# Token-major query, key and value projection with rotary positions on VectorE, in a hybrid decoder block on eight cores

## The chip, the cores and the metric

One Trainium2 chip, all 8 cores. Each core has TensorE (PE, matmuls into PSUM; its weight loads are listed as PEld), VectorE (DVE), ScalarE (ACT), GpSimd (POOL) and SyncE (SP), each with its own instruction queue in order, and 16 DMA engines. The metric is device time in microseconds (us) of the slowest core. The cores work on separate tokens and exchange nothing.

## The reference

Input x is (2, 8192, 1024) float32. One block:

```python
h = rms_norm(x, norm_gain[l])
proj = h @ w_in[l]                                   # 1024 x 4352
pool_u, pool_z, q, k, v, attn_z, gate_logits = jnp.split(proj, SPLIT_POINTS, axis=-1)
pooled = causal_multiscale_pool(pool_u)              # trailing windows 2/4/8/16, mean - token
pooled = einsum('bsgc,gcd->bsgd', pooled, pool_w[l]) * pool_scale[l]
pool_branch = (pooled * silu(pool_z)) @ w_branch_pool[l]
q = apply_rope(q.reshape(B, S, 8, 64), cos, sin)     # [t1*cos - t2*sin, t2*cos + t1*sin]
k = apply_rope(k.reshape(B, S, 2, 64), cos, sin)
o = sliding_window_gqa_with_sinks(q, k, v.reshape(B, S, 2, 64), attn_sinks[l])   # window 128
attn_branch = (o * silu(attn_z)) @ w_branch_attn[l]
gates = sigmoid(gate_logits).reshape(B, S, 2, D_MODEL)
x = x + (gates[:, :, 0] * pool_branch + gates[:, :, 1] * attn_branch) @ w_out[l]
return rms_norm(x, final_gain)
```

Eight query heads and two key/value heads of 64. Each block of 128 queries sees its own and the previous block of keys.

## The kernel before

Each core takes 2048 tokens of one sequence, in four groups s = 0 to 3 of W = 512 tokens (four tiles of 128), and 128 tokens ahead of them (the halo) for keys, values and pooling history. Matmuls are bf16, except the rotations of the rotary positions, which are fp32. All weights are loaded once by GpSimd's queue with a cast to bf16: keys/values, pooling, queries, attention gate z, pooling weights, pooling gate; after the first projections the rest.

A group passes through these stages. They are Python generators, and each `yield` ends a step:

- `stage_a1` (a): loads x, takes the root mean square (`norm_sq`: sum of squares on ScalarE, then two small GpSimd operations, L303 and L306), scales into xs on ScalarE (`norm_cp`), transposes on TensorE (`norm_pe`, eight 128x128 blocks, L334) and evicts to hT with the gain on VectorE (L337). Values are projected token-major (`v_part`, L384, 128 columns at a time), keys channel-major (`fm_chunk`, L349: eight matmuls of 512 tokens).
- `stage_a2`: four channel-major query chunks, and the first pooling chunk (`pool_a`). Each chunk of keys or queries is rotated: ScalarE copies it from PSUM to fp32 (L358), one fp32 matmul with the permutation rm swaps the halves (L366), VectorE multiplies by sine (L368) and cosine (L371) and adds into bf16 (L373). Two buffer pairs alternate, (qkf, t2) and (pA, pB); the second is also the pooling's. cos and sin tables of a group are loaded by SP at the start of the group.
- `stage_b` (b): per tile, scores for the two key/value heads (L430), exp on ScalarE (L434), mask on VectorE (L440), P times V (L450), normalising with z on VectorE (L457 to L466), transposing back (L477); in between a pooling chunk (`pool_a`, its window sums on GpSimd, L496 and L502; `pool_b` with L525 to L534).
- `stage_m` (m): for eight chunks of output channels both gates (L349), both branch projections (L666, L671), merged on VectorE and GpSimd (L674, L678, L682).
- `stage_o` (o): per tile two halves of the output projection (L710, eight matmuls each), after the second the residual add on VectorE (L720) and the sum of squares (L301) with L303 and L306; in the next step, after the first half of the next tile, the final scaling on VectorE (L693) and the store from GpSimd's queue (L699).

There is one instruction stream per engine, in the order in which the Python program issues the work. `drive` sets that order: it takes one step from each of its generators in turn. The sequence is a1(0) and a2(0); b(0) with a1(1), a2(1) joining once b(0) has its last scores (qT is one buffer); then for s = 0, 1: b(s+1) with m(s), then a1(s+2), a2(s+2) with o(s); b(3) with m(2), o(2); m(3); o(3). A "pf" step starts the loads and squares of a later a1. `Sched.op` derives waits from buffer reads and writes; a VectorE or ScalarE instruction waits in its queue and all behind it wait too.

PSUM has eight banks. `alloc1` gives out single banks, 4 to 7 first; `alloc2` pairs, the longest free of (0, 1) and (2, 3) first. A released bank is reused at once in program order, and its next writer waits for its last reader.

Of the kernel before, what the change touches and what calls it, by code (L numbers as in the profile page):

```python
# [101 lines left out]
def build_program(debug_taps=()):  # L102
    nc = bass.Bass("TRN2", target_bir_lowering=False)
# [29 lines left out]
    with es:  # L133
# [738 lines left out]
```

How the kernel before makes its waits and increments, by code:

```python
        def replay(eng, name):  # L775
            for fn, wl, key, inc in S.streams[name]:
                for k, v in wl:
                    eng.wait_ge(sems[k], v)
                if fn is not None:
                    fn(eng).then_inc(sems[key], inc)
```

## Time and profile before

| | |
|---|---|
| runs of the kernel, us | 498.89, 501.15, 526.73; median 501.15 |
| span of the profiled execution, us | 498.1 (slowest core; the cores 494.2 to 498.1) |
| TensorE busy | 425.2 us, 85% |
| VectorE busy | 248.7 us, 50% |
| ScalarE busy | 176.8 us, 35% |
| GpSimd busy | 141.3 us, 28% |
| chain that ended last | TensorE 70%, DMA 10%, VectorE 7% |

The profile gives the span, not the whole time of its execution; the lowest run lies 0.8 us above it. Busy time counts instructions in execution; matmuls overlap and their ends are modelled, so the distance from the start of one chain to the start of the next tells more than its listed length. "Idle before" in brackets is the time in which an engine had nothing in execution before an instruction, with what released it. The chain that ended last is followed back from the last instruction.

### The profile page before, as it was taken

The numbers are of one execution on the slowest core, as the hardware profiler recorded it, in microseconds if no ns is written. First come the engines' busy times: TensorE is split into PE (matmuls) and PEld (weight loads), VectorE is DVE, ScalarE is ACT, GpSimd is POOL, SyncE is SP. The second block draws the span as 40 slices with busy tenths as digits, with TensorE's granted clock in tenths as the row PEclk, the third lists the DMA queues.
The fourth block names the chain that finished last, engine by engine and source line by source line (L and its number), as shares of the span: only waits on it lengthen the run. The fifth ranks groups of instructions, "written<-read, shape, count | busy, mean of one in ns | idle before, by whom it ended". The sixth has DMA issues, their size and how long they took to land.

```text
span 498.1 us, 7123 instructions; the slowest of 8 cores (494.2 to 498.1 us)
## 1 busy us (share of the span) xinstructions
PE 425.2 (85%) x2322; PEld 196.1 (39%) x2322; DVE 248.7 (50%) x351; ACT 176.8 (35%) x283; POOL 141.3 (28%) x202
## 2 busy tenths in 40 slices
PE   0086789879999998999999989999999877999840
PEld 0062344333444444444444444444444333444320
DVE  1041666766566626584666446654544454322233
ACT  2431555523473325323654243332433222212010
POOL 5200342511355222222345232214142511232121
PEclk9997899999999999999999999999999997999895
DMA  8999499998031000541040002420000014200042
GB/s 169 243 228 200 64 180 178 164 170 153 1 118 52 2 0 2 185 160 37 2 170 0 2 0 94 161 86 0 1 1 2 2 70 182 86 0 1 0 154 100
DMA packets 18772, 42.57 MB, mean 85 GB/s; under 512 B 1328, under 2 KB 7088, under 8 KB 18736
## 3 DMA queue, kind: packets, MB, share of 16 engines
q0 software_dynamic: 11824, 21.63, 22.1%
q1 hardware_dynamic: 6912, 20.49, 12.7%
q8 instruction: 19, 0.31, 0.3%
q14 instruction: 17, 0.14, 0.1%
HBM read 46.97 MB, written 8.39 MB: 111 GB/s over the span
## 4 chain that ended last, share of the span: by engine, by line
PE 70%; DMA 10%; DVE 7%; issue 5%; POOL 4%; ACT 2%; DVEq 0%; ACTq 0%; POOLq 0%; SPq 0%
PE ps L349 38%; DMA sb_w_in<-w_in_l 8%; PE ps L710 8%; PE ps L666 6%; PE ps L671 6%; PE ps L395 4%; PE ps L430 3%; PE ps L366 3%; PE ps L450 1%; DMA sb_ro<-x_c 1%; DMA out_c<-sb_ro 1%; DVE sb_ro L693 1%; POOL sb_mT L682 1%; PE ps L532 1%; DVE sb_qkf L371 1%
## 5 line engine op out<-in xcount | busy, mean ns | idle before, releaser
L349 PE MATMUL ps<-sb_hT,sb_w_in 128*128 128x512 bf16 (+1 forms) x968 | 220.5, 377 | 4.0 <-DMA sb_w_in<-w_in_l 4.0
L349 PEld LDWEIGHTS ps<-sb_hT,sb_w_in 128*128 128x128 bf16 x968 | 90.9, 99 | 115.6 <-issue 21.3
L682 POOL TENSOR_TENSOR sb_mT<-sb_sg 128x512 bf16<-128x512 f32 x32 | 42.6, 1330 | 140.2 <-DVE sb_sg L678 108.0
L710 PE MATMUL ps<-sb_w_out,sb_mT 128*128 128x512 bf16 x256 | 63.0, 399 | 8.9 <-POOL sb_mT L682 3.7
L674 DVE SCALAR_TENSOR_TENSOR sb_sg<-sb_sg,ps 128x512 f32<-128x512 f32 x32 | 21.9, 683 | 48.9 <-PE ps L666 48.9
L655 ACT ACTIVATE sb_sg<-ps 128x512 f32<-128x512 f32 x32 | 19.1, 596 | 73.4 <-POOL sb_mT L682 44.7
L440 DVE TENSOR_TENSOR sb_PT<-sb_PT,sb_msk 128x1024 bf16<-128x1024 bf16 x32 | 26.7, 833 | 34.4 <-ACT sb_PT L434 34.3
L301 ACT ACTIVATE sb_sg<-sb_ro 128x1024 bf16<-128x1024 f32 x16 | 16.9, 1057 | 71.6 <-DVE sb_ro L720 65.8
L710 PEld LDWEIGHTS ps<-sb_w_out,sb_mT 128*128 128x128 bf16 x256 | 25.4, 102 | 41.2 <-issue 17.7
L434 ACT ACTIVATE sb_PT<-ps 128x1024 bf16<-128x1024 f32 x32 | 32.6, 1020 | 13.2 <-PE ps L430 13.1
L303 POOL TENSOR_SCALAR sb_st<-sb_st 128x1 f32<-128x1 f32 x33 | 6.6, 199 | 103.9 <-ACT sb_sg L301 56.4
L693 DVE SCALAR_TENSOR_TENSOR sb_ro<-sb_ro,sb_st,sb_fg 128x1024 f32<-128x1024 f32 x16 | 20.5, 1283 | 28.4 <-POOL sb_st L306 27.0
L334 PE MATMUL ps<-sb_idb,sb_xs 128*128 128x128 bf16 x136 | 12.1, 245 | 26.1 <-ACT sb_xs L324 25.9
L666 PE MATMUL ps<-sb_gpT,sb_w_bp 128*128 128x512 bf16 x128 | 32.9, 379 | 0.0
L671 PE MATMUL ps<-sb_goT,sb_w_ba 128*128 128x512 bf16 x128 | 32.8, 379 | 0.0
L395 PE MATMUL ps<-sb_w_in,sb_hT 128*128 128x512 bf16 x128 | 30.4, 380 | 0.0
L337 DVE TENSOR_TENSOR sb_hT<-ps,sb_cst 128x1024 bf16<-128x1024 bf16 x17 | 20.3, 1219 | 19.5 <-PE ps L334 14.9
L720 DVE SCALAR_TENSOR_TENSOR sb_ro<-ps,sb_ro 128x1024 f32<-128x1024 f32 x16 | 19.5, 1222 | 20.1 <-PE ps L710 12.4
L660 ACT ACTIVATE sb_sg<-ps 128x512 f32<-128x512 f32 x32 | 19.1, 597 | 26.9 <-PE ps L349 20.3
L678 DVE SCALAR_TENSOR_TENSOR sb_sg<-sb_sg,ps 128x512 f32<-128x512 f32 x32 | 21.9, 684 | 3.2 <-PE ps L671 1.9
L489 ACT ACTIVATE sb_pu<-ps 128x512 f32<-128x512 f32 x16 | 9.5, 595 | 34.9 <-PE ps L349 29.1
L334 PEld LDWEIGHTS ps<-sb_idb,sb_xs 128*128 128x128 bf16 x136 | 9.6, 109 | 30.5 <-issue 29.7
(80 smaller groups left out, 460.0 us busy)
## 6 DMA issues: line engine op xcount, KB each, us to landing
sb_ro<-x_c SPq DMA_DIRECT2D x20, 512.0 KB, 3.7
out_c<-sb_ro POOLq DMA_DIRECT2D x16, 512.0 KB, 3.0
sb_xa<-x_c SPq DMA_DIRECT2D x12, 512.0 KB, 5.4
sb_w_in<-w_in_l POOLq DMA_DIRECT2D x4, 1024.0 KB, 42.4
sb_w_in<-w_in_l POOLq DMA_DIRECT2D x2, 2048.0 KB, 37.8
sb_w_out<-w_out_l POOLq DMA_DIRECT2D x1, 2048.0 KB, 55.6
sb_cs<-cosT SPq DMA_DIRECT2D x4, 256.0 KB, 4.4
sb_sn<-sinT SPq DMA_DIRECT2D x4, 256.0 KB, 4.8
```

Source lines behind the costliest of these rows:

```text
L334: op("pe", lambda e, kc=kc: e.transpose(out=tp[:, kc * 128:(kc + 1) * 128], in_=xs[xsi][:, kc * 128:(kc + 1) * 128], identity=idb[:, :]), ...
L349: op("pe", lambda e, kc=kc: e.matmul(bank(bk, n), lhsT=w_in[:, kc, c0:c0 + 128], rhs=hT[hi][:, kc, 0:n], start=(kc == 0), stop=(kc == 7)), ...
L395: op("pe", lambda e, kc=kc: e.matmul(bank(bz), lhsT=hT[hi][:, kc, t * 128:(t + 1) * 128], rhs=w_in[:, kc, C_Z:C_Z + 512], start=(kc == 0), ...
L434: op("act", lambda e: e.activation(out=PT[pti][:, :, :, :].rearrange("p a j q -> p (a j q)"), in_=S2, func=AF.Exp, scale=0.125), reads=[b_ ...
L440: op("dve", lambda e: e.tensor_tensor(out=PT[pti][:, :, :, :], in0=PT[pti][:, :, :, :], in1=mpair, op=ALU.mult), reads=[b_PT[pti], b_msk], ...
L666: op("pe", lambda e, kc=kc, bp=bp, oc=oc: e.matmul(bank(bp), lhsT=w_bp[:, kc, oc * 128:(oc + 1) * 128], rhs=gpT[hi][:, kc, :], start=(kc = ...
L671: op("pe", lambda e, kc=kc, ba=ba, oc=oc: e.matmul(bank(ba), lhsT=w_ba[:, kc, oc * 128:(oc + 1) * 128], rhs=goT[hi][:, kc, :], start=(kc = ...
L674: op("dve", lambda e, bp=bp: e.scalar_tensor_tensor(out=sg0[:, :], in0=sg0[:, :], scalar=1.0, in1=bank(bp), op0=ALU.add, op1=ALU.mult), re ...
L678: op("dve", lambda e, ba=ba: e.scalar_tensor_tensor(out=sg1[:, :], in0=sg1[:, :], scalar=1.0, in1=bank(ba), op0=ALU.add, op1=ALU.mult), re ...
L682: op("pool", lambda e, oc=oc: e.tensor_tensor(out=mT[:, oc, :], in0=sg0[:, :], in1=sg1[:, :], op=ALU.add), reads=[b_sg0, b_sg1], writes=[b ...
L693: op("dve", lambda e: e.scalar_tensor_tensor(out=ro[ri][:, :], in0=ro[ri][:, :], scalar=st[:, i:i + 1], in1=fg[:, :], op0=ALU.mult, op1=AL ...
L710: op("pe", lambda e, kc=kc, half=half, yb=yb, t=t: e.matmul(bank(yb + half), lhsT=mT[:, kc, t * 128:(t + 1) * 128], rhs=w_out[:, kc, half ...
```

## The change

Queries, keys and values of a tile are projected in one go, token-major: tokens on partitions, 512 query columns into one PSUM bank and 128 key plus 128 value columns into the next (`qkv_mm`). VectorE multiplies the 640 query and key columns from PSUM by cosine and, with the halves of each head read in swapped order, by sine with sign, copies the values, and adds the two products into bf16 (`qr`, two buffers). `qkv_tr` transposes the five 128x128 blocks in bf16 on TensorE, and ScalarE copies them to qT and kT. It is issued one tile after its `qkv_mm`. The fp32 rotations, `rope_copy`, `rope_rest`, `v_part` and the four query chunks of `stage_a2` go, and `stage_a2` holds the first pooling chunk alone. qT has two buffers, and scores wait for their tile's part. cos and sin for all 17 tiles are loaded at the start, ahead of the first x tiles, and the four loads of each later on go. The scratch for DMA descriptors is halved, from the default 16384 bytes per partition.

```diff
-    nc = bass.Bass("TRN2", target_bir_lowering=False)
+    nc = bass.Bass("TRN2", target_bir_lowering=False, dynamic_dma_scratch_size=8192)
...
-        load(rm[:, :], idr_d[:, 128:256], [b_rm])
-        load(qkf[:, 0:128], idr_d[:, 0:128], [b_qkf])
-        load(t2[:, 0:512], msk_d[:, :], [b_t2])
-        load(csh[:, :], cos_d[:, 0:128], [b_csh])
-        load(snh[:, :], sin_d[:, 0:128], [b_snh])
+        load(qa[:, 0:128], idr_d[:, :], [b_qa])
+        load(qb[:, 0:512], msk_d[:, :], [b_qb])
+        load(cosb[:, :, :], cos_d[:, :, :], [b_cos])
+        load(sinb[:, :, :], sin_d[:, :, :], [b_sin])
...
+        def qkv_mm(gt, hi, t, halo=False):
+            qi = cnt["qr"] % 2
+            cnt["qr"] += 1
+            sl = gt % 9
+            b0 = alloc2()
+            hs = hT[hi]
+            c0 = t * 128
+            if not halo:
+                for kc in range(8):
+                    op("pe", lambda e, kc=kc: e.matmul(bank(b0), lhsT=hs[:, kc, c0:c0 + 128],
+                                                       rhs=w_in[:, kc, C_Q:C_Q + 512], start=(kc == 0), stop=(kc == 7)),
+                       reads=[b_w["q"], b_hT[hi][t]], writes=[b_bank[b0]])
+            for kc in range(8):
+                op("pe", lambda e, kc=kc: e.matmul(bank(b0 + 1, 256), lhsT=hs[:, kc, c0:c0 + 128],
+                                                   rhs=w_in[:, kc, C_K:C_K + 256], start=(kc == 0), stop=(kc == 7)),
+                   reads=[b_w["k"], b_w["v"], b_hT[hi][t]], writes=[b_bank[b0 + 1]])
+            lo = 512 if halo else 0
+            nh = (640 - lo) // 64
+            src = ps[:, b0 * 512 + lo:b0 * 512 + 640]
+            bks = [b_bank[b0 + 1]] if halo else [b_bank[b0], b_bank[b0 + 1]]
+            op("dve", lambda e: e.tensor_tensor(out=qa[:, lo:640].rearrange("p (h d) -> p h d", d=32),
+                                                in0=src.rearrange("p (h d) -> p h d", d=32),
+                                                in1=cosb[:, gt, :].unsqueeze(1).to_broadcast([128, 2 * nh, 32]), op=ALU.mult),
+               reads=bks + [b_cos], writes=[b_qa])
+            op("dve", lambda e: e.tensor_tensor(
+                out=qb[:, lo:640].rearrange("p (h a d) -> p h a d", a=2, d=32),
+                in0=src.rearrange("p (h a d) -> p h a d", a=2, d=32)[:, :, ::-1, :],
+                in1=sinb[:, gt, :].rearrange("p (a d) -> p a d", a=2).unsqueeze(1).to_broadcast([128, nh, 2, 32]),
+                op=ALU.mult),
+               reads=bks + [b_sin], writes=[b_qb])
+            op("dve", lambda e: e.tensor_copy(out=vA[:, sl, :, 0:64],
+                                              in_=bank(b0 + 1)[:, 128:256].rearrange("p (g d) -> p g d", g=2)),
+               reads=[b_bank[b0 + 1], b_vones], writes=[b_vA[sl]])
+            op("dve", lambda e: e.tensor_tensor(out=qr[qi][:, lo:640], in0=qa[:, lo:640], in1=qb[:, lo:640], op=ALU.add),
+               reads=[b_qa, b_qb], writes=[b_qr[qi]])
+            rel(b0, b0 + 1)
+            return gt, hi, t, qi, halo
+
+        def qkv_tr(gt, hi, t, qi, halo):
+            sl = gt % 9
+            bk = alloc1()
+            tp = bank_bf(bk)
+            for c in range(4 if halo else 0, 5):
+                op("pe", lambda e, c=c: e.transpose(out=tp[:, c * 128:(c + 1) * 128],
+                                                    in_=qr[qi][:, c * 128:(c + 1) * 128], identity=idb[:, :]),
+                   reads=[b_qr[qi], b_idb], writes=[b_bank[bk]])
+            if not halo:
+                op("act", lambda e: e.activation(out=qT[hi][:, :, t * 128:(t + 1) * 128],
+                                                 in_=tp[:, 0:512].rearrange("p (c q) -> p c q", c=4), func=AF.Copy),
+                   reads=[b_bank[bk]], writes=[b_qT[hi][t]])
+            op("act", lambda e: e.activation(out=kT[:, sl * 128:(sl + 1) * 128], in_=tp[:, 512:640], func=AF.Copy),
+               reads=[b_bank[bk]], writes=[b_kT[sl]])
             rel(bk)
...
         def halo_proj():
-            bk = fm_chunk(C_K, "k", 1, 128)
-            rope_chunk(bk, 128, kT[:, 0:128], [b_kT[0]], (csh, snh, b_csh, b_snh), slot=1)
-            v_part(0, 1, 0)
+            qkv_tr(*qkv_mm(0, 1, 0, halo=True))
...
+            pq = None
+            if s == 0:
+                pn = None
+                for t in range(4):
+                    norm_pe(t % 2, hi, t)
+                    if t + 2 < 4:
+                        norm_cp(*pend[t])
+                    yield
+                halo_proj()
+                yield
             for t in range(4):
...
+                if s > 0:
+                    norm_pe(t % 2, hi, t)
+                    if t + 2 < 4:
+                        norm_cp(*(pend[t] if head else sq(t + 2)))
+                    yield
+                cur = qkv_mm(gt0 + t, hi, t)
+                yield ("pf" if (s == 0 and t == 1) else None)
+                if pq is not None:
+                    qkv_tr(*pq)
+                pq = cur
                 yield
...
+            qkv_tr(*pq)
             yield
...
         def stage_a2(s):
...
-            pool_a(s, 0, hi)()
+            pool_a(s, 0, s % 2)()
             yield
```

## Rows read from the trace of the kernel before

**Rows 1.** Busy time by stage: b(0)+a(1), b(1)+m(0), a(2)+o(0), a(3)+o(1).

```profile
core 6: us, PE busy (x) PEld busy (x) DVE busy (x) ACT busy (x) POOL busy (x), PEclk, DMA share, GB/s
...
61.73:116.74 55.01, 47.65 (x311) 22.81 (x310) 38.59 (x67) 23.25 (x35) 17.88 (x23) 1.00 1.03 171
116.74:186.26 69.52, 69.52 (x381) 30.68 (x380) 38.51 (x57) 30.39 (x46) 23.95 (x29) 1.00 0.16 47
186.26:221.73 35.47, 32.75 (x187) 16.24 (x186) 23.31 (x27) 12.51 (x23) 8.61 (x17) 1.00 0.30 112
...
291.47:326.67 35.20, 32.76 (x188) 16.24 (x187) 23.32 (x27) 12.51 (x23) 8.57 (x17) 1.00 0.26 97
```

**Rows 2.** Groups by line and shape: count, busy us, mean ns, idle before.

```profile
L337 DVE TENSOR_TENSOR sb_hT<-ps,sb_cst 128x1024 bf16<-128x1024 bf16 x17 | 20.3, 1219 | 19.5 <-PE ps L334 14.9 <-PE ps L384 4.5
...
L368 DVE TENSOR_TENSOR sb_t<-ps,sb_sn 128x512 f32<-128x512 f32 x12 | 8.2, 687 | 9.0 <-PE ps L366 8.4 <-PE ps L477 0.5
...
L366 PE MATMUL ps<-sb_qkf,sb_rm x24: 592/592/1061, 38.2 to 324.5; 128*128 128x512 f32 x24
L366 PE MATMUL ps<-sb_pA,sb_rm x18: 275/592/667, 30.7 to 323.0; 128*128 128x512 f32 x16, 128*128 128x128 f32 x2
```

**Rows 3.** TensorE in order of time, a(2)+o(0): start us, length us, what, idle.

```profile
186.26 1.06 PE L334 MATMUL ps<-sb_idb,sb_xs 128*128 128x128 bf16 x16
188.50 0.61 PE L384 MATMUL ps<-sb_w_in,sb_hT 128*128 128x128 bf16 x8 [1.18 <-DVE sb_hT L337]
188.94 1.89 PE L710 MATMUL ps<-sb_w_out,sb_mT 128*128 128x512 bf16 x8
...
215.02 1.02 PE L366 MATMUL ps<-sb_qkf,sb_rm 128*128 128x512 f32 x2
215.88 1.89 PE L349 MATMUL ps<-sb_hT,sb_w_in 128*128 128x512 bf16 x8
217.61 1.02 PE L366 MATMUL ps<-sb_pA,sb_rm 128*128 128x512 f32 x2
```

**Rows 4.** VectorE in order of time, a(2)+o(0).

```profile
187.14 2.35 DVE L337 TENSOR_TENSOR sb_hT<-ps,sb_cst 128x1024 bf16<-128x1024 bf16 x2
...
199.39 1.23 DVE L720 SCALAR_TENSOR_TENSOR sb_ro<-ps,sb_ro 128x1024 f32<-128x1024 f32 x1 [0.33 <-PE ps L710]
203.16 1.29 DVE L693 SCALAR_TENSOR_TENSOR sb_ro<-sb_ro,sb_st,sb_fg 128x1024 f32<-128x1024 f32 x1 [2.54 <-POOL sb_st L306]
204.36 0.68 DVE L368 TENSOR_TENSOR sb_t<-ps,sb_sn 128x512 f32<-128x512 f32 x1
204.96 0.68 DVE L371 TENSOR_TENSOR sb_qkf<-sb_qkf,sb_cs 128x512 f32<-128x512 f32 x1
```

**Rows 5.** TensorE after idle stretches, in order of time.

```profile
56.52 1.15 PE L366 MATMUL ps<-sb_pA,sb_rm 128*128 128x512 f32 x2 [2.54 <-ACT sb_pA L358]
...
59.16 2.72 PE L349 MATMUL ps<-sb_hT,sb_w_in 128*128 128x512 bf16 x8
61.73 1.46 PE L395 MATMUL ps<-sb_w_in,sb_hT 128*128 128x512 bf16 x6
...
103.11 0.38 PE L532 MATMUL ps<-sb_pooled,sb_pw 128*128 128x512 bf16 x1 [2.77 <-DVE sb_pooled L518]
...
413.47 6.45 PE L710 MATMUL ps<-sb_w_out,sb_mT 128*128 128x512 bf16 x16 [3.11 <-DVE sb_den L457]
```

**Rows 6.** TensorE, 58 to 60 us: length, busy us (instructions), granted clock, DMA share, GB/s.

```profile
58.00:60.00 2.00, 2.00 (x4) 0.50 0.00 0
```

**Rows 7.** Line L462: durations min/median/max ns, first and last start.

```profile
L462 DVE TENSOR_TENSOR sb_sz<-sb_sz,sb_rden x16: 691/1441/1812, 75.6 to 413.8; 128x512 f32<-128x512 f32 x16
```

**Rows 8.** TensorE in the head, in order of time.

```profile
35.03 1.89 PE L349 MATMUL ps<-sb_hT,sb_w_in 128*128 128x512 bf16 x8
...
43.27 5.53 PE L349 MATMUL ps<-sb_hT,sb_w_in 128*128 128x512 bf16 x16 [4.01 <-DMA sb_w_in<-w_in_l]
```

**Rows 9.** The page, 40 slices of 12.5 us: what the DMA engines moved.

```profile
GB/s 169 243 228 200 64 180 178 164 170 153 1 118 52 2 0 2 185 160 37 2 170 0 2 0 94 161 86 0 1 1 2 2 70 182 86 0 1 0 154 100
```

More of the change, by code:

```diff
@@ L19 @@
 NS = T // W
+NT = T // 128 + 1
 IN_COLS = 4352
@@ L376, in rope_chunk @@
-        def rope_chunk(bk, n, dst_ap, dst_bufs, tabs=None, slot=0):
-            rope_copy(bk, n, slot)
-            rope_rest(n, dst_ap, dst_bufs, tabs, slot)
-        def v_part(gt, hi, t):
-            sl = gt % 9
-            bv = alloc1()
-            for kc in range(8):
-                op("pe", lambda e, kc=kc: e.matmul(bank(bv, 128), lhsT=hT[hi][:, kc, t * 128:(t + 1) * 128],
-                                                   rhs=w_in[:, kc, C_V:C_V + 128], start=(kc == 0), stop=(kc == 7)),
-                   reads=[b_w["v"], b_hT[hi][t]], writes=[b_bank[bv]])
-            op("act", lambda e: e.activation(out=vA[:, sl, :, 0:64],
-                                             in_=bank(bv, 128).rearrange("p (g d) -> p g d", g=2), func=AF.Copy),
-               reads=[b_bank[bv], b_vones], writes=[b_vA[sl]])
-            rel(bv)
+        def qkv_mm(gt, hi, t, halo=False):
[35 more added lines that the diff above has]
+            return gt, hi, t, qi, halo
@@ L560, in stage_a1 @@
             yield
-            load(cs[:, :], cos_d[:, 128 + s * W:128 + (s + 1) * W], [b_cs])
-            load(sn[:, :], sin_d[:, 128 + s * W:128 + (s + 1) * W], [b_sn])
-            for t in range(4):
-                norm_pe(t % 2, hi, t)
-                pn = None
-                if t + 2 < 4:
-                    pn = pend[t] if head else sq(t + 2)
-                if s > 0 and 0 < t < 3:
-                    v_part(gt0 + t - 1, hi, t - 1)
-                if pn is not None:
-                    norm_cp(*pn)
-                yield
@@ L588, in stage_a1 @@
+            qkv_tr(*pq)
             yield
         def stage_a2(s):
-            hi = s % 2
-            prev = None
-            for c in range(4):
-                bk = fm_chunk(C_Q + c * 128, "q", hi, W)
-                rope_copy(bk, W, (c + 1) % 2)
-                if prev is not None:
-                    rope_rest(W, prev[0], prev[1], slot=prev[2])
-                prev = (qT[:, c, :], [b_qT[c]], (c + 1) % 2)
-                yield ("pf" if (s == 0 and c == 1) else None)
-            rope_rest(W, prev[0], prev[1], slot=prev[2])
@@ L820, in _host_layout @@
     }
-    idr = np.zeros((128, 256), f32)
-    idr[:, 0:128] = np.eye(128, dtype=f32)
-    for a in range(128):
-        idr[a, 128 + (a + 32 if a % 64 < 32 else a - 32)] = 1.0
-    shared["idr"] = idr
+    shared["idr"] = np.eye(128, dtype=f32)
     sidx, tidx = np.meshgrid(np.arange(128), np.arange(128), indexing="ij")
```

77 lines of the change are left out of this document (21 added, 56 removed).

## The prediction

> **What bounds the kernel now.** I read the stretches first, one per stage. While attention of one block row runs with the gates of another (116.74 to 186.26), TensorE is busy for the whole 69.52 us: only TensorE work taken away could help there, and the change takes none from it. Idle TensorE time stands where projections run: 7.36 us of 55.01 in b(0)+a(1), 2.72 of 35.47 and 2.44 of 35.20 in the two stages a(s+2)+o(s) [rows 1]. A busy second isn't a full one (ends are modelled), so I then went through the order of the instructions, start to start. A chain of eight 512-column matmuls takes 1.73 us (215.88 to 217.61), a rotation in fp32 0.86 us (215.02 to 215.88), sixteen transposes 1.06, so five about 0.3 [rows 3]. Last I read VectorE in the same stage, to see what stands in its queue in what order: an output tile's final scaling (L693) starts 2.54 us after the residual add before it (L720) has ended, since ScalarE's sum of squares and GpSimd's power lie between; VectorE does nothing in that time and everything issued later waits behind [rows 4]. Before the change that costs TensorE little: the four hT evictions are issued early, and query chunks wait for nothing that VectorE makes.
>
> **TensorE's work.** Gone are 20 rotations of 512 columns and a short one: 42 records, 592 ns each at the median group [rows 2], 20 x 0.86 = 17.2 us start to start. Added are 16 x 5 transposes, 16 x 0.3 = 4.8 us. Queries are the same columns in another order, and keys with values cost the same: before 1.73 for keys plus 4 x 0.44 for values per stage (188.50 to 188.94) [rows 3], after 4 x 8 matmuls of 256, half of 1.73 each, 4 x 0.87. So TensorE loses 12.4 us of work, 3.1 per stage.
>
> **VectorE's work.** Per tile two multiplies of 640 from PSUM, a value copy of 128, an add of 640. The 512 form lasts 687 ns [rows 2]; at L337's rate (1219 ns for 1024, so 1.04 ns per element) 640 last 0.82. Independent ones start 0.60 apart for 512 (204.36, 204.96) [rows 4], so 0.74 for 640, 0.21 for 128. From the first to the end of the add 2.5 us, the next may start after 2.44; four tiles 10 us, where before five chunks of three took 10.3. ScalarE's load falls a little. Nothing in the trace reads PSUM with two 32-element halves swapped; lower bound the plain 0.82, upper bound a doubling (+0.8 per tile, +3 per stage); I take the plain one, as L337 with a broadcast operand and L462 with 64-element runs have their plain rate at the least [rows 2, 7].
>
> The Trainium skill ("VectorE: DVE Perf Modes", The DRAIN you can't avoid) says that a VectorE operation doesn't start until the one before has left the pipe. The starts 0.60 apart under operations of 0.68 [rows 4] differ from that a little; by the rule a tile would take 2.75, about 0.7 us more in each stage below. I keep 2.5.
>
> The add has two operands in SBUF. L462, also such a one, lasts 691 ns at the least and 1441 at the median, up to 1812 [rows 7], and its long ones lie beside GpSimd's adds. At most 1.1 us for each add that meets one; GpSimd is busy 17.88 of 55.01 us in b(0)+a(1), 8.61 of 35.47 in a(2)+o(0) [rows 1]. A third of four adds: 0 to 1.5 us, I take 0.
>
> The Trainium skill ("SBUF — State Buffer", the section on two separate sides) gives that as a lock: a VectorE operation with two SBUF inputs and a GpSimd operation exclude each other. The row agrees. By the rule the sum would carry the 1.5 us just bounded; the 40 operations of L371 and L373 that go have two such inputs as well.
>
> **Stage a(2)+o(0), walked through.** The loop takes one step of the projection and one of the output in turn. In the new order: transposes of tile 0, its projection, output halves, transposes of tile 1, and so on; each hT eviction (1.22) is now issued after whatever the output put into VectorE's queue before it, and the projection waits for it.
> - 186.26: transposes of tile 0; VectorE still at the gates, eviction 187.14 to 188.36, projection 188.50 to 191.10 (as now, where values start at 188.50 [rows 3]). Output tile 0 to 194.56. Transposes 1, half an output, eviction 195.96 to 197.18: 0.6 us idle, projection to 199.92, half an output to 201.65.
> - VectorE: rotation of tile 1 to 202.6, L720 of output 1 to 203.84, then 2.54 of nothing, L693 to 207.66, and only then the eviction of tile 2, 207.58 to 208.80. TensorE has run out at 205.84: **3.1 us idle**. Projection 2 to 211.54, half outputs and a transposition to 215.28, transposes 3.
> - VectorE has rotation 2, L693, L720 ahead of eviction 3: to 217.90; TensorE idle since 215.73, **2.3 us**. Projection 3 to 220.64, transposes back of tile 2, then those of tile 3 with nothing between: they wait for the whole rotation, to 223.56, **2.6 us**. Pooling chunk to 225.57, where now 221.73.
>
> So 39.3 us for 35.47: +3.8, although 3.1 us of work are gone. a(3)+o(1) has the same steps [rows 1]: together +7.7. Bounds: without the 3.1 us stall +0.7 each; with doubled PSUM reads +6.8 each.
>
> **Stage b(0)+a(1).** The 13 projection steps now go in turn with 19 steps of attention, before seven did and the query chunks came after. TensorE's work before: 17 chains of 1.73 (29.4), five rotations 4.3, values 1.8, and some 10 for scores, P·V, transposes and pooling matmuls (their columns at the chains' rate give 8.7, and small ones run slower): 45.5 of 55.01 us [rows 1, 3], so 9.5 idle. After: 42.4. Walked likewise: tile 0's projection waits 2.1 us for its eviction; the first P·V 1.4 for a PSUM pair that the rotation still reads; projections 1 and 2 1.4 and 0.9; the output transposition of tile 1 2.1, since its VectorE operations now stand behind a rotation; the fourth tile's pooling matmul 1.7 (2.77 before [rows 5]); and the last output transposition 2.4, which query chunks hid before; some 1.2 in small ones: 13.2. So 55.6, +0.5; bounds: all idle time filled, -12.6; two evictions more as late as those of a(2)+o(0), +5.
>
> **Head.** The query weights end the wait at 43.27; keys were projected by then (35.03) [rows 8]. Now keys and values wait with the queries: 4 x 0.87 moved behind the arrival, four rotations and the ring between query chunks gone. From 43.27 the first tile at the low clock, as the query chunks start now (sixteen matmuls in 5.53 us instead of 3.46): 12 x 0.43 = 5.1 us, then three at 2.6 to 3.1, the last rotation uncovered (2.6), pooling chunk: end at 62.0, before 61.73 [rows 5]. On the SP queue the whole tables, 816 KB, now stand ahead of the first x tiles, 192 KB of loads go: 624 KB more, at the 228 to 243 GB/s of those slices [rows 9] 2.7 us, at half of it 5. From the keys at 35.03 to 43.27 [rows 8] there are 8 us of cover; with that gone it would cost the 5. The descriptor scratch is halved; if GpSimd stalled at issue the late weights would come later, at a place where matmuls wait for none. +0.3, bounds 0 and +5.
>
> The four sine and cosine loads per kernel and the wait of SP for the rotation that they held are off the path: 0. Attention, gates and output matmuls elsewhere: unchanged.
>
> **The clock.** After 2.54 idle us the granted clock fell for a stretch to the lower of its two levels, 0.50 or 1.2 GHz [rows 6]: 3.45 us of work took 5.21 (56.52 to 61.73), 1.8 lost; after 3.11 sixteen chains' matmuls took 6.45, where 3.6 is usual; after 2.77 (103.11) nothing fell [rows 5]. The change makes six idle stretches of 2.3 to 3.1 us in the two a+o stages. None to six falls, 0 to 11; I take one, +1.8, against the stages' average of 1.00 so far [rows 1].
>
> **Sum.** +7.7 +0.5 +0.3 +1.8 = +10.3 on a span of 498.1. The lowest run is 0.8 above that span, the median of the runs (501.15) 3.05: 498.1 + 10.3 + 0.8 = 509.2.
>
> **The rivals.**
> - *The clock falls at most gaps.* Same stalls, four to six falls: 7 to 11 instead of 1.8, 514 to 518. For: two of the three gaps above. Against: between these gaps TensorE is now dense. 0.18.
> - *The stalls are covered.* If L693's operands come before eviction 2 is due, and the last rotation hides behind other work, each a+o stage takes 39.3 - 3.1 - 2.6 = 33.6 us; with the first stall alone gone 36.2. Against 35.47 that is -1.9 to +0.7 each, with +0.8 for b(0) and the head: 496 to 501, and one fall of the clock to 503. For: the walk leans on 2.54 us at one place. Against: that wait is in the trace, and VectorE takes its queue in order. 0.20.
> - *TensorE is the bound, and the kernel not slower.* 12.4 us of work go: 498.9 - 12.4 = 486.5, and down to 477 if the spread-out projections also fill the 9.5 idle us of b(0). It decides if evictions come before TensorE has run out of output halves, that is if L693 stands less than 0.5 us on VectorE before eviction 2. For: the full stages show TensorE as the bound. Against: the change touches none of those. 0.15.
> - The forecast: own range 503 to 514. 0.47.
>
> **How the numbers follow.** Range 492 to 518: it leaves out most of the third rival and the top of the first, and holds the bounds of single terms (+6.8 for doubled reads, +5 for late x). About 2% is what a measurement of this kernel tells from no change, 491 to 511 around the runs. Faster 0.15 (third rival); slower 0.18 plus half the forecast's, 0.41; within 0.44.
>
> **What would show it.** In the profile after: a+o stages of 39 us with waits of projection matmuls for the hT eviction (L337) of 2 to 3 us, one wait of the back transposes for the last rotation of 2.6, fp32 rotations gone, granted clock under 1.00 in these stages if it falls. Wrong: evictions ahead of L693, stages under 35 us; PSUM multiplies over 1 us; x tiles late past 43.

## The result, and the profile after

The changed kernel takes 525.48 us (median of 6 runs; before, beside it, 500.74): ratio 1.048, 95% interval 1.042 to 1.054, slower. The ratio leaves out the runs in which one die ran slower (two of the six after, one of the six before); the medians include them. The profiled execution spans 520.2 us on its slowest core for 498.1. The medians of the dies are 516.9 and 518.2 us for 495.8 and 496.1, so every core shares the loss.

The stages that answer to [rows 1], after; busy time by stage, core 5. Columns: stretch, its length, busy us (instructions) of five engines, granted clock, DMA share, GB/s. The last row is two microseconds behind a wait, from another answer of the same view.

```profile
62.69:126.70 64.01, 47.90 (x313) 23.63 (x312) 39.08 (x69) 22.01 (x34) 19.06 (x26) 0.93 0.87 140
126.70:198.52 71.82, 71.82 (x383) 31.39 (x382) 36.85 (x54) 30.38 (x46) 22.54 (x26) 0.97 0.09 30
198.52:241.11 42.59, 32.89 (x190) 17.12 (x189) 25.02 (x30) 12.03 (x22) 9.05 (x17) 0.92 0.26 99
...
311.01:353.26 42.25, 32.55 (x189) 16.80 (x188) 25.03 (x30) 12.03 (x22) 8.94 (x17) 0.92 0.27 100
...
231.00:233.00 2.00, 2.00 (x6) 0.73 (x5) 1.28 (x1) 0.00 (x0) 0.44 (x1) 0.50 0.00 0
```

Against [rows 1] the granted clock is no longer 1.00 in the stages with projections, and their idle time has grown: TensorE is busy for 32.89 of 42.59 us in a(2)+o(0), where it was for 32.75 of 35.47. Where the time went, by stretches of the two slowest cores:

| stretch | before | after | difference | predicted |
|---|---|---|---|---|
| head, to b(0) | 61.73 | 62.69 | +1.0 | +0.3 |
| b(0)+a(1) | 55.01 | 64.01 | +9.0 | +0.5 |
| b(1)+m(0) | 69.52 | 71.82 | +2.3 | 0 |
| a(2)+o(0) | 35.47 | 42.59 | +7.1 | +3.8 |
| b(2)+m(1) | 69.74 | 69.90 | +0.2 | 0 |
| a(3)+o(1) | 35.20 | 42.25 | +7.0 | +3.8 |
| rest | 171.43 | 166.94 | -4.5 | 0 |
| clock, wherever it falls | | | | +1.8 |
| span | 498.1 | 520.2 | +22.1 | +10.3 |

The rest is shorter because the granted clock fell twice in the tail of core 6 before: after 3.11 us of idle time [rows 5] sixteen matmuls took 6.45, and after 2.35 us (at 463.93) sixty-four took 15.49. On core 5 after, sixteen behind a wait of 3.69 us there take the usual 3.61, and the sixty-four take 13.97.

TensorE's waits, changed kernel, as the profile sums them (us in total, times, longest):

```profile
PE ps L361 <- DVE sb_hT L335: 16.7, 10, 2.9
PE ps L395 <- DVE sb_qr L385: 8.7, 4, 2.5
...
PE ps L489 <- DVE sb_go L478: 5.5, 2, 5.1
```

TensorE in order of time, changed kernel (start, length, what; in brackets the idle time before it and what ended that):

```profile
70.00 3.52 PE L361 MATMUL ps<-sb_w_in,sb_hT 128*128 128x512 bf16 x8 [1.99 <-DVE sb_hT L335]
...
117.54 3.28 PE L347 MATMUL ps<-sb_hT,sb_w_in 128*128 128x512 bf16 x8
...
126.33 0.58 PE L489 MATMUL ps<-sb_idb,sb_go 128*128 128x128 bf16 x4 [5.06 <-DVE sb_go L478]
126.70 3.62 PE L409 MATMUL ps<-sb_w_in,sb_hT 128*128 128x512 bf16 x8
...
221.19 1.89 PE L361 MATMUL ps<-sb_w_in,sb_hT 128*128 128x512 bf16 x8 [2.88 <-DVE sb_hT L335]
...
230.36 3.45 PE L361 MATMUL ps<-sb_w_in,sb_hT 128*128 128x512 bf16 x8 [2.23 <-DVE sb_hT L335]
...
237.54 0.69 PE L395 MATMUL ps<-sb_idb,sb_qr 128*128 128x128 bf16 x5 [2.46 <-DVE sb_qr L385]
238.03 3.24 PE L347 MATMUL ps<-sb_hT,sb_w_in 128*128 128x512 bf16 x8
...
333.68 3.18 PE L361 MATMUL ps<-sb_w_in,sb_hT 128*128 128x512 bf16 x8 [2.87 <-DVE sb_hT L335]
...
344.14 1.89 PE L361 MATMUL ps<-sb_w_in,sb_hT 128*128 128x512 bf16 x8 [2.23 <-DVE sb_hT L335]
...
349.92 3.55 PE L347 MATMUL ps<-sb_hT,sb_w_in 128*128 128x512 bf16 x8
```

Two things are to be seen. The three waits of a(2)+o(0) that the walk named (third tile, fourth tile, last rotation) stand there, 2.88, 2.23 and 2.46 us. And behind some waits eight matmuls last 3.2 to 3.6 us instead of 1.89: the granted clock is 0.50 there (231 to 233 us above), the lower of its two levels. VectorE in order of time says why TensorE waits:

```profile
123.41 0.69 DVE L522 SCALAR_TENSOR_TENSOR sb_pooled<-sb_pA,sb_pu 128x512 bf16<-128x512 f32 x1 [4.53 <-POOL sb_pA L508]
124.02 0.16 DVE L469 TENSOR_TENSOR sb_den<-ps,sb_esink 128x8 f32<-128x8 f32 x1
...
125.38 0.69 DVE L478 TENSOR_TENSOR sb_go<-ps,sb_sz 128x512 bf16<-128x512 f32 x1
...
212.52 0.82 DVE L372 TENSOR_TENSOR sb_qa<-ps,sb_cosb 128x640 f32<-128x640 f32 x1 [0.32 <-PE ps L365]
213.26 0.81 DVE L376 TENSOR_TENSOR sb_qb<-ps,sb_sinb 128x640 f32<-128x640 f32 x1
...
214.19 0.82 DVE L385 TENSOR_TENSOR sb_qr<-sb_qa,sb_qb 128x640 bf16<-128x640 f32 x1
...
218.62 1.28 DVE L690 SCALAR_TENSOR_TENSOR sb_ro<-sb_ro,sb_st,sb_fg 128x1024 f32<-128x1024 f32 x1 [2.49 <-POOL sb_st L304]
219.82 1.22 DVE L335 TENSOR_TENSOR sb_hT<-ps,sb_cst 128x1024 bf16<-128x1024 bf16 x1
```

In the first group the end of group 1's pooling chunk (L522) waits 4.53 us for GpSimd with the last attention finish (L469 to L478) behind it, and TensorE waits for that finish. In the second a rotation (L372 to L385) is followed by the final scaling (L690), which waits 2.49 us for GpSimd with the third tile's eviction (L335) behind it.

### The profile page after: what moved, and what is told of

Read it like the earlier page. It is cut to its first block, busy times and chain, and to the rows that moved or that the text cites. A ratio compares the mean times of both kernels' runs of the same rounds, so it can differ in the third digit from the quotient of the medians.

```text
span 520.2 us, 7014 instructions; the slowest of 8 cores (514.4 to 520.2 us)
## 1 busy us (share of the span) xinstructions
PE 420.9 (81%) x2321; PEld 198.9 (38%) x2321; DVE 248.0 (48%) x356; ACT 173.9 (33%) x278; POOL 140.3 (27%) x202
## 4 chain that ended last, share of the span: by engine, by line
PE 67%; DMA 13%; DVE 9%; issue 5%; POOL 4%; ACT 2%; DVEq 0%; POOLq 0%; ACTq 0%; SPq 0%
PE ps L347 31%; DMA sb_w_in<-w_in_l 8%; PE ps L361 6%; PE ps L663 5%; PE ps L668 5%; PE ps L707 5%; PE ps L409 4%; PE ps L442 3%; DMA sb_ro<-x_c 3%; PE ps L365 3%; DMA out_c<-sb_ro 2%; DVE sb_hT L335 2%; DVE sb_ro L717 1%; PE ps L462 1%; DVE sb_qa L372 1%
## 5 line engine op out<-in xcount | busy, mean ns | idle before, releaser
L347 PE MATMUL ps<-sb_hT,sb_w_in 128*128 128x512 bf16 (+1 forms) x800 | 185.7, 384 | 0.0
L347 PEld LDWEIGHTS ps<-sb_hT,sb_w_in 128*128 128x128 bf16 x800 | 76.5, 101 | 90.3 <-issue 13.3
L707 PE MATMUL ps<-sb_w_out,sb_mT 128*128 128x512 bf16 x256 | 58.3, 379 | 9.6 <-POOL sb_mT L679 3.8
L361 PE MATMUL ps<-sb_w_in,sb_hT 128*128 128x512 bf16 x128 | 36.7, 439 | 26.8 <-DVE sb_hT L335 16.7
L671 DVE SCALAR_TENSOR_TENSOR sb_sg<-sb_sg,ps 128x512 f32<-128x512 f32 x32 | 21.9, 684 | 49.3 <-PE ps L663 49.3
L299 ACT ACTIVATE sb_sg<-sb_ro 128x1024 bf16<-128x1024 f32 x16 | 16.9, 1056 | 71.1 <-DVE sb_ro L717 64.7
L707 PEld LDWEIGHTS ps<-sb_w_out,sb_mT 128*128 128x128 bf16 x256 | 24.5, 98 | 36.4 <-issue 10.3
L690 DVE SCALAR_TENSOR_TENSOR sb_ro<-sb_ro,sb_st,sb_fg 128x1024 f32<-128x1024 f32 x16 | 20.5, 1283 | 26.3 <-POOL sb_st L304 26.3
L409 PE MATMUL ps<-sb_w_in,sb_hT 128*128 128x512 bf16 x128 | 32.2, 396 | 0.0
L372 DVE TENSOR_TENSOR sb_qa<-ps,sb_cosb 128x640 f32<-128x640 f32 (+1 forms) x17 | 13.5, 793 | 38.1 <-PE ps L365 30.4
L361 PEld LDWEIGHTS ps<-sb_w_in,sb_hT 128*128 128x128 bf16 x128 | 12.9, 108 | 46.2 <-issue 37.8
L335 DVE TENSOR_TENSOR sb_hT<-ps,sb_cst 128x1024 bf16<-128x1024 bf16 x17 | 20.6, 1219 | 17.7 <-PE ps L332 16.3
```

The costliest lines, as they stand in the source:

```text
L335: op("dve", lambda e: e.tensor_tensor(out=hT[hi][:, :, t * 128:(t + 1) * 128], in0=tp.rearrange("p (k t) -> p k t", k=8), in1=gain_b, op=A ...
L347: op("pe", lambda e, kc=kc: e.matmul(bank(bk, n), lhsT=w_in[:, kc, c0:c0 + 128], rhs=hT[hi][:, kc, 0:n], start=(kc == 0), stop=(kc == 7)), ...
L361: op("pe", lambda e, kc=kc: e.matmul(bank(b0), lhsT=hs[:, kc, c0:c0 + 128], rhs=w_in[:, kc, C_Q:C_Q + 512], start=(kc == 0), stop=(kc == 7 ...
L409: op("pe", lambda e, kc=kc: e.matmul(bank(bz), lhsT=hT[hi][:, kc, t * 128:(t + 1) * 128], rhs=w_in[:, kc, C_Z:C_Z + 512], start=(kc == 0), ...
L671: op("dve", lambda e, bp=bp: e.scalar_tensor_tensor(out=sg0[:, :], in0=sg0[:, :], scalar=1.0, in1=bank(bp), op0=ALU.add, op1=ALU.mult), re ...
L707: op("pe", lambda e, kc=kc, half=half, yb=yb, t=t: e.matmul(bank(yb + half), lhsT=mT[:, kc, t * 128:(t + 1) * 128], rhs=w_out[:, kc, half ...
```

## The experiments

The queue theory: the projections cost what they should, and the loss is three places in VectorE's queue where the new order puts what TensorE needs behind an operation that waits for another engine, with the clock falls that these stalls bring. The rival at first, called the load theory: the token-major projection gives VectorE and the PSUM pairs more to do than a stage can hide, so that a wait taken away comes back at the next place and order changes little. Later rivals stand with their runs. Unless said otherwise a ratio is to the kernel before.

**1. The pooling chunk of group 1 behind the attention's finish.**

```diff
         def stage_a2(s):
+            if s == 1:
+                yield
             pool_a(s, 0, s % 2)()
```

> The first pooling chunk of group 1 is issued one step later, behind the normalising of the last attention tile of group 0; nothing else moves. Queue theory (what stands ahead on VectorE, waiting for GpSimd, keeps TensorE idle, and the idle stretch lowers the granted clock): the 5.06 us of idle TensorE before the last output transposition of b(0) fall under 1 us, and the low-clock stretch behind it (2.7 us) goes: 6 to 7.5 us less than the changed kernel, 518 to 520, ratio to before 1.033 to 1.037. Load theory (token-major projection gives VectorE and the PSUM pairs more to do than the stage can hide; a wait taken away comes back at the next place): under 2 us gained, ratio 1.044 or more.

Measured: 518.53 us, 1.034 (1.031 to 1.037). VectorE, this run:

```profile
121.48 0.69 DVE L478 TENSOR_TENSOR sb_go<-ps,sb_sz 128x512 bf16<-128x512 f32 x1
125.21 0.69 DVE L522 SCALAR_TENSOR_TENSOR sb_pooled<-sb_pA,sb_pu 128x512 bf16<-128x512 f32 x1 [3.03 <-POOL sb_pA L508]
```

L522 still waits for GpSimd, but the finish is ahead of it, and TensorE's wait of 5.06 us is gone. b(0)+a(1) takes 58.36 us (64.35 to 122.71) for 64.01. One step of order is worth 7 us (1.048 less 1.034, of 501).

**2. The evictions ahead.** The transposes of tiles 0 and 1 are issued together, those of tile t+2 behind projection t, so each eviction enters VectorE's queue one tile earlier.

```diff
+            if s > 0:
+                for t in range(2):
+                    norm_pe(t, hi, t)
+                    norm_cp(*(pend[t] if head else sq(t + 2)))
+                    yield
             for t in range(4):
-                if s > 0:
-                    norm_pe(t % 2, hi, t)
-                    if t + 2 < 4:
-                        norm_cp(*(pend[t] if head else sq(t + 2)))
-                    yield
                 cur = qkv_mm(gt0 + t, hi, t)
                 yield ("pf" if (s == 0 and t == 1) else None)
+                if s > 0 and t < 2:
+                    norm_pe(t, hi, t + 2)
```

> The transposes of the normalised tiles and their hT evictions run two tiles ahead of the projections again (tiles 0 and 1 first, tile t+2 behind projection t), for groups 1 to 3; same operations. Queue theory: waits of the query matmuls for the hT eviction fall from 16.7 us in all to under 4, and with them the low-clock stretches in the a(s+2)+o(s) stages that follow them: 5 to 7 us less in each of the two stages, 2 to 4 in b(0)+a(1), 12 to 17 together, 509 to 513, ratio 1.017 to 1.025. Load theory: the waits move to PSUM pairs, to the back transposes or to the output's residual add; under 5 us gained, ratio 1.038 or more.

Measured: 507.51 us, 1.0115 (1.008 to 1.015): 18 us gained where 12 to 17 were expected. TensorE, this run:

```profile
210.87 1.89 PE L361 MATMUL ps<-sb_w_in,sb_hT 128*128 128x512 bf16 x8 [0.18 <-DVE sb_ro L719]
...
233.30 0.38 PE L544 MATMUL ps<-sb_pooled,sb_pw 128*128 128x512 bf16 x1 [3.24 <-DVE sb_pooled L522]
233.52 2.65 PE L347 MATMUL ps<-sb_hT,sb_w_in 128*128 128x512 bf16 x8
```

The waits for hT fall from ten (16.7 us) to one (1.5 us). A new one shows at the start of b(2): the pooling matmul waits for the pooled tile.

**3. The last rotation covered.** For groups 0, 2 and 3 the pooling chunk goes ahead of the last back-transposes.

```diff
+            fin = pool_a(s, 0, hi) if s != 1 else None
             qkv_tr(*pq)
+            if fin is not None:
+                fin()
...
         def stage_a2(s):
+            if s != 1:
+                return
             pool_a(s, 0, s % 2)()
```

> In groups 0, 2 and 3 the first pooling chunk (eight matmuls, 1.73 us) is issued ahead of the last back transposes instead of behind them; same operations. Queue theory: the three waits of 2.46 us of the last back transposes fall to about 0.7, and the low-clock stretches behind two of them (1.3 and 1.6 us) go: 5 to 8 us less, 517 to 520, ratio 1.032 to 1.038. Load theory: under 2 us, ratio 1.044 or more.

Measured: 516.14 us, 1.030 (1.027 to 1.034). The waits for the last rotation drop from four (8.7 us) to two (1.5 us). The 9 us gained are a little more than the 5 to 8 expected.

**4. All three.**

> The three moves together: pooling chunk of group 1 behind the last normalising, evictions two tiles ahead, pooling chunk ahead of the last back transposes. Queue theory: the gains add, 23 to 30 us, 495 to 502, ratio 0.99 to 1.005, TensorE's 12 us less of work then nearly paid out against what stays of idle time. Load theory: above 510, ratio 1.02 or more.

Measured: 500.89 us, 0.999 (0.997 to 1.002). The same work in another order has none of the loss left. The gains do not simply add, though: made singly the three moves are worth 7, 18 and 9 us, made together 24. a(2)+o(0) is now 32.19 us, 3.3 under [rows 1], and b(0)+a(1) 52.53, but b(2)+m(1) takes 77.08 for 69.74 before: the gain stops at the next wait, at the start of that stage. TensorE, ScalarE and GpSimd, this run:

```profile
224.88 0.59 PE L544 MATMUL ps<-sb_pooled,sb_pw 128*128 128x512 bf16 x1 [3.90 <-DVE sb_pooled L522]
225.26 3.62 PE L347 MATMUL ps<-sb_hT,sb_w_in 128*128 128x512 bf16 x8
```

```profile
217.15 1.06 ACT L299 ACTIVATE sb_sg<-sb_ro 128x1024 bf16<-128x1024 f32 x1 [5.55 <-DVE sb_ro L726]
...
218.84 0.60 ACT L501 ACTIVATE sb_pu<-ps 128x512 f32<-128x512 f32 x1
```

```profile
221.39 0.59 POOL L705 DMA_DIRECT2D out_c<-sb_ro  x1 [2.03 <-DVE sb_ro L699]
...
222.78 1.06 POOL L508 TENSOR_TENSOR sb_pA<-sb_pu 128x527 f32<-128x527 f32 x1
```

The copy of the pooling chunk (L501) stands on ScalarE behind the last output tile's sum of squares (L299), and GpSimd's adds behind the store of an output tile.

**5. The idle time filled with useless work.** The order of the changed kernel is kept; in groups 2 and 3 eight matmuls that nobody reads go ahead of the third and fourth projection and of the last back-transposes.

```diff
...
+                if s > 1 and t > 1:
+                    dummies(hi)
                 cur = qkv_mm(gt0 + t, hi, t)
...
+            if s > 1:
+                dummies(hi)
             qkv_tr(*pq)
```

> The changed kernel with work that nobody reads added: eight matmuls of 512 columns on TensorE ahead of the projections of the third and fourth tile and ahead of the last back-transposes, in groups 2 and 3 alone. The waits there (2.88, 2.23 and 2.46 us in a(2)+o(0)) stay, since VectorE's and ScalarE's queues are untouched, but 1.73 us of each are filled. Theory that a gap of over 2 us makes the granted clock fall and the work behind it is dear: the two falls of each stage (3.45 and 3.24 us for eight matmuls in place of 1.73) go, 1.7 and 1.5 us in two stages, so 4 to 7 us off 525: ratio 1.035 to 1.041, and a(2)+o(0) takes 38.5 to 40.5 us in place of 42.6. Rival, that the clock falls come from elsewhere (the back-transposes, the whole chip's load) and the gap alone costs: no gain, the fillers do no good or run late, ratio 1.046 to 1.060.

Measured: 519.41 us, 1.037 (1.035 to 1.040). TensorE, this run (L554 is the filler):

```profile
217.59 1.89 PE L554 MATMUL ps<-sb_w_in,sb_hT 128*128 128x512 bf16 x8
220.64 1.89 PE L361 MATMUL ps<-sb_w_in,sb_hT 128*128 128x512 bf16 x8 [1.15 <-DVE sb_hT L335]
...
227.41 1.89 PE L554 MATMUL ps<-sb_w_in,sb_hT 128*128 128x512 bf16 x8
230.77 1.89 PE L361 MATMUL ps<-sb_w_in,sb_hT 128*128 128x512 bf16 x8 [1.47 <-DVE sb_hT L335]
...
236.55 1.89 PE L347 MATMUL ps<-sb_hT,sb_w_in 128*128 128x512 bf16 x8
```

The projections wait for the same evictions, and no matmul is slow: a(2)+o(0) takes 40.31 us (197.96 to 238.27) at a granted clock of 1.00 for 42.59 at 0.92. Work added makes the kernel 5.4 us faster (0.0107 of 500.74), so in these two stages the falls come from the gaps and not from the transposes, which stay, and cost about that much.

**6. The descriptor scratch alone.**

```diff
-    nc = bass.Bass("TRN2", target_bir_lowering=False)
+    nc = bass.Bass("TRN2", target_bir_lowering=False, dynamic_dma_scratch_size=8192)
```

> The kernel before with nothing changed but the size of the scratch for DMA descriptors, 8192 as in the changed kernel. Theory that the whole loss comes from the order of work and the size has no part: ratio 0.997 to 1.003. Rival, that smaller scratch makes SP's and POOL's DMA issues wait for room: ratio 1.01 or more, with the x tiles and the stores landing later.

Measured: 501.85 us, 1.0027 (1.0006 to 1.0049). At most half a per cent, against a loss of 4.8%.

**7. The pooling chunk two tiles earlier.** On top of runs 1 and 2: chunk behind the second tile's projection, its end behind the third's; the last back-transposes of each group behind the z chunk of the next stage.

```diff
                 pq = cur
+                if t == 1 and s != 1:
+                    fin = pool_a(s, 0, hi)
+                if t == 2 and s != 1:
+                    fin()
                 yield
-            qkv_tr(*pq)
-            yield
+            last_tr[s] = pq
...
             z_part(hi, 0, 0)
+            qkv_tr(*last_tr[s])
             pool_b(0, hi, hi)
```

> The changed kernel with the evictions of the norm ahead and the pooling of group 1 behind the attention's finish, as in the run with all three orders; but the first pooling chunk of groups 0, 2 and 3 stands two tiles earlier (behind the second tile's projection), and each group's last back-transposes stand behind the z chunk of the next stage. Queue theory: the pooling's inputs no longer stand behind the last output's sum of squares on ScalarE and its store on POOL, so the waits of 3.90 and 3.60 us for the pooled tile at the start of b(2) and b(3) go, and with them the slow matmuls behind (3.62 for eight in place of 1.73, 6.35 for sixteen in place of 3.45): 7.5 + 4.8 = some 12 us at most off 500.9, ratio 0.976 to 0.988, below the kernel before. Rival, that VectorE is the bound of these stages and a wait that is taken away comes back elsewhere: ratio 0.994 to 1.005.

Measured: 505.02 us, 1.008 (1.006 to 1.010): a miss, slower than run 4. TensorE and VectorE, this run:

```profile
201.29 3.57 PE L347 MATMUL ps<-sb_hT,sb_w_in 128*128 128x512 bf16 x8 [3.27 <-DVE sb_hT L335]
204.65 3.19 PE L719 MATMUL ps<-sb_w_out,sb_mT 128*128 128x512 bf16 x8
```

```profile
198.79 1.22 DVE L729 SCALAR_TENSOR_TENSOR sb_ro<-ps,sb_ro 128x1024 f32<-128x1024 f32 x1
199.93 1.21 DVE L335 TENSOR_TENSOR sb_hT<-ps,sb_cst 128x1024 bf16<-128x1024 bf16 x1
```

The chunk needs all four tiles of hT, and the fourth's eviction stands behind a rotation and a residual add. The wait for the pooled tile went (TensorE now waits 1.08 us at that place, for something else), and one of 3.27 with two slow chains came.

**8. One tile later.** The edit is shown against run 7. Chunk behind the third tile's projection, its end behind the fourth's; the last back-transposes behind the first pooling chunk of the next stage.

```diff
-                if t == 1 and s != 1:
+                if t == 2 and s != 1:
                     fin = pool_a(s, 0, hi)
-                if t == 2 and s != 1:
+                if t == 3 and s != 1:
                     fin()
...
-            qkv_tr(*last_tr[s])
             pool_b(0, hi, hi)
+            qkv_tr(*last_tr[s])
```

> As the run with the pooling early and the last rotation late, but the first pooling chunk of groups 0, 2 and 3 stands behind the third tile's projection (its end behind the fourth's), one tile later, and the last back-transposes behind the first pooling chunk of the next stage and not ahead of it. Queue theory: the early chunk lost because it needs the fourth tile's normalized columns, whose eviction stood on VectorE behind an output tile's residual (TensorE waited 3.27 us at 201.29, then 3.57 and 3.19 us for eight matmuls in place of 1.73); one tile later that eviction is done, so 3.3 us of wait and 3.3 us of low clock go in each of two stages, some 6 to 13 us off 505: ratio 0.983 to 0.997. Rival, that these stages have no slack left on VectorE and the wait turns up elsewhere: ratio 0.997 to 1.010.

Measured: 489.43 us, 0.977 (0.974 to 0.980), better than expected and 2.3% faster than the kernel before. Busy time by stage, this run:

```profile
58.93:109.41 50.48, 45.40 (x315) 23.14 (x313) 41.40 (x72) 21.27 (x34) 15.84 (x20) 0.97 1.02 160
...
179.21:210.09 30.88, 29.17 (x184) 15.79 (x183) 21.46 (x28) 9.72 (x17) 8.97 (x17) 1.00 0.27 84
210.09:284.40 74.31, 71.62 (x389) 31.30 (x386) 40.50 (x59) 32.09 (x51) 23.88 (x30) 0.98 0.15 51
```

Against [rows 1]: b(0)+a(1) 50.48 for 55.01, a(2)+o(0) 30.88 for 35.47. But what a(2)+o(0) gains the stage behind it loses: b(2)+m(1) is 4.6 us longer, and the two together take 105.19 us for 105.21 before. Of the 10.3 us by which the span is shorter (487.8 for 498.1), 4.5 lie in b(0)+a(1), 2.8 in the head, and 3.2 in a(3)+o(1) with all that follows. VectorE at the start of b(2), this run:

```profile
214.83 1.28 DVE L702 SCALAR_TENSOR_TENSOR sb_ro<-sb_ro,sb_st,sb_fg 128x1024 f32<-128x1024 f32 x1 [2.22 <-ACT sb_sz L412]
216.04 0.68 DVE L414 SCALAR_TENSOR_TENSOR sb_sz<-sb_sz,ps 128x512 f32<-128x512 f32 x1
```

It is the same pattern again: the z product (L414) stands behind the final scaling of the last output tile (L702), which waits for GpSimd's L304 (214.09 to 214.65; the profile puts the wait down to ScalarE) with VectorE idle for 2.22 us, and TensorE waits 2.23 us for it, with slow matmuls behind. An order that moves this wait was not tried. Nor was the kernel before put into a better order, so how much of the 2.3% it would gain by order alone is not shown.

**9. Without the sine multiply.** The sum takes the cosine product twice, so the rotation is left out and only its length tested; the order is the changed kernel's. The rival: length on VectorE is nothing.

```diff
-            op("dve", lambda e: e.tensor_tensor(
-                out=qb[:, lo:640]...
-               reads=bks + [b_sin], writes=[b_qb])
...
-                                                in1=qb[:, lo:640], op=ALU.add),
+                                                in1=qa[:, lo:640], op=ALU.add),
```

> The changed kernel without the sine multiply of the rotation (the sum adds the cosine product twice, so the queries and keys aren't rotated rightly); the order of all that is left stays. It is one VectorE operation of 0.81 us, 0.74 us from start to start, for each of 17 tiles. Queue theory: each of the three waits of an a+o stage is 0.7 to 0.8 us shorter (2.88, 2.23, 2.46 become some 2.1, 1.5, 1.7), the same in a(1) for four, and the clock falls behind the waits that come under 2 us go too, 1.4 us each for two to five of them: 4.4 + 2 to 3 + 3 to 7, together 8 to 14 us off 525, ratio 1.020 to 1.033. Rival, that the order of the work alone sets the stalls and the length of VectorE's chain is nothing: ratio 1.043 to 1.050.

Measured: 516.05 us, 1.032 (1.026 to 1.037), the dear end of what the queue theory gave. TensorE, this run:

```profile
215.54 1.89 PE L361 MATMUL ps<-sb_w_in,sb_hT 128*128 128x512 bf16 x8 [2.28 <-DVE sb_hT L335]
...
225.69 3.57 PE L361 MATMUL ps<-sb_w_in,sb_hT 128*128 128x512 bf16 x8 [3.21 <-DVE sb_hT L335]
...
232.97 0.44 PE L389 MATMUL ps<-sb_idb,sb_qr 128*128 128x128 bf16 x5 [1.48 <-DVE sb_qr L379]
```

The first and the third wait shrink by 0.6 and 1.0 us; the second grows from 2.23 to 3.21, since the residual add ahead of the fourth eviction now waits 1.82 us for its x tile (L711 at 223.18). A multiply less on each of 17 tiles is worth about 8 us (1.048 less 1.032, of 501); three changes of order that take no work away are worth 24 (runs 1 to 4).

## Why the prediction fell short

The direction, the mechanism and the three places in the a+o stages were right, the size was not: 525.5 for 509.2, outside the range of 492 to 518. Two terms of the sum were mis-sized, the clock and b(0)+a(1). By the prediction's own steps:

- **The walk of a(2)+o(0): right.** It gave waits of 0.6, 3.1, 2.3 and 2.6 us; they are 0.51, 2.88, 2.23 and 2.46. The slow matmuls behind two of them (start to start 3.24 in place of 1.72 from 230.36, 3.08 in place of 1.73 from 238.03, and some 0.3 on the short ones between) make 3.2 us, so 7.1 is 3.9 at full clock, predicted 3.8. The order of VectorE's queue was read from the program, not hit by luck: the third eviction starts 21.30 us into the stage (219.82), predicted 21.32. Run 2 shows the mechanism: evictions ahead of the final scaling, and the waits are gone.
- **VectorE's prices: right.** The rotation from the start of its cosine multiply (212.52) to the end of the add (215.01) lasts 2.49, predicted 2.5. The multiply with swapped halves lasts 814 ns at the median, below the plain 824 of the cosine one, so the doubling that widened the range did not come. The add keeps 816 and its longest is 817, but no add met one of GpSimd's window sums in the changed kernel, so this does not test the bound of 1.1 us; in run 8 one did (at 90.92), and lasted 1.18 us. By the rule that the prediction took from the Trainium skill ("VectorE: DVE Perf Modes", The DRAIN you can't avoid), an operation waits until the one before has left the pipe, which would have made that 2.73 (0.82 + 0.81 + 0.28 + 0.82). The same section of the Trainium skill adds that an operation which is not held starts earlier, and the starts 0.74 apart under operations of 0.82 agree with this.
- **The clock, "I take one, +1.8": the step that failed first.** In the profiled execution seven chains of eight start slow (at 70.00, 117.54, 126.70, 230.36, 238.03, 333.68 and 349.92 us), behind waits of 2.0 to 5.1 us, 1.3 to 1.7 us dearer each and some 12 us in sum with what spills over. Against these stand some 6 us that core 6 lost to falls before (at 56.52, 413.47 and 463.93) and core 5 after did not. The rival that the clock falls at most gaps had 0.18 and 514 to 518: it counted the six gaps of the a+o stages alone, and four of those six brought a fall on core 5, 35 of 48 on the eight cores. Run 5 shows the cause: the gaps filled, no fall, 5.4 us back. The argument against the rival, that TensorE is dense between the gaps, did not hold. And the row that most spoke for few falls was one core's: after 2.77 idle us nothing fell on core 6 (103.11 [rows 5]), but on the other seven cores of the same trace the same gap is followed by a slow chain. Core 0 before:

```profile
100.36 0.38 PE L532 MATMUL ps<-sb_pooled,sb_pw 128*128 128x512 bf16 x1 [2.76 <-DVE sb_pooled L518]
...
100.92 3.47 PE L349 MATMUL ps<-sb_hT,sb_w_in 128*128 128x512 bf16 x8
```

- **b(0)+a(1), "+0.5": the second.** Of 64.01 us 47.90 are busy, about 3.0 of these being slow chains (from 70.00 and 117.54); idle are 16.1, predicted 13.2. Of the 2.9 too many, 2.7 are one wait: the last output transposition waits 5.06 and not 2.4. The walk saw only that query chunks no longer hide it; on VectorE the attention's finish stands behind the end of group 1's pooling chunk, which itself waits for GpSimd. The other misses nearly cancel (the output transposition of tile 1 waits 0.48 and not 2.1, the fourth tile's pooling matmul 2.55 and not 1.7). The rest, 2.5 us, comes from a sum that mixes two counts: the waits (13.2) are as the profile counts them, the work (45.5 before, 42.4 after) is counted start to start, where the profile has 47.65 busy before. By the profile's count the work fell from 47.65 to 44.9 at full clock, by 2.8, near the 3.1 reckoned. Run 1 gave back 7 us for moving that chunk, more than the wait alone, since the slow matmuls at 126.70 and 130.12, in b(1)+m(0), went with it.
- **The head, +0.3:** measured +1.0. The x tiles were not late (the first transposes start at 10.97, before 10.85). The query weights ended the wait at 43.86 for 43.27, which is 0.6 of it; before, the cores on which TensorE waited for them differ by more (42.78 to 43.99), and with the smaller scratch alone (run 6) they came at 41.57 to 44.06, so no part of the scratch is seen.
- **TensorE's work, -3.1 per a+o stage: right, and buried.** At full clock a(2)+o(0) has 29.7 us busy (32.89 less the 3.2 of slow matmuls) where before had 32.75; run 4, with no slow matmul there, has 29.78. The rival that TensorE is the bound gave 486.5 on the condition that evictions come before TensorE has run out. The changed kernel doesn't meet it; run 8 does, and takes 489.4. That this lies near 486.5 is in part luck: in run 8 b(2)+m(1) takes back what a(2)+o(0) gains.
- **Span to median:** the sum took 0.8 us between them, the distance of the lowest run, where the kernel before's own median lay 3.05 above the span. After, the profiled execution was the fastest of its runs, and the median lies 5.3 above its span. These 4.5 too few and the 11.8 missing in the span are the 16.3.

Open: which gap brings a fall. The 2.88 us ahead of the third projection of a(2)+o(0) (221.19 on core 5) bring none on any of the eight cores, the 2.87 at the same place of a(3)+o(1) (333.68) one on all eight; the 2.23 us ahead of the fourth bring one on seven cores in the first stage (230.36) and on four in the second. So the place counts and not the length of the gap alone, but no run shows what decides it.

## What to carry to other kernels

Walk every in-order queue that a moved step passes, in each stage where it runs, down to the operation that itself waits for a third engine: here one such operation ahead of the finish cost 7 us. Price a stall on TensorE with the work behind it: in the a+o stages a gap of 2 to 3 us cost another 1.5 us more often than not (35 of 48). Look at all cores before a price is taken from one row: the core that was read here was the one of eight without a fall. When a change saves work and the kernel gets slower, reorder before rejecting it: the same work in another order went from 4.8% slower to 2.3% faster, though the old kernel was not reordered beside it.

## What the runs showed of the hardware

The granted clock fell behind gaps shorter than the 2.54 us of the prediction's rows: after 1.99 us in the changed kernel (at 70.00, eight matmuls in 3.52), and after 1.52 us in run 7 (at 67.33, eight in 3.55), but not behind each, and not on each core. Work that nobody needs, put into such gaps, made the kernel faster by 1% (run 5). And an operand of VectorE read from PSUM with its 32-element halves swapped costs the plain rate, 814 ns for 640 columns where the plain read beside it takes 824.
